# Layer front in another order, a second PSUM tile, y rows ahead of parameters, keys' gain folded, idle turns of TensorE

## The diff under test

The second tile of a layer gets PSUM of its own, so its rows are transposed ahead of the first projection. In ScalarE's order the rounding comes ahead of the heads' roots, and the latents' rows ahead of the next squares. In the second layer the first three tiles are completed and the first two normalized ahead of the loop, and the last tile's sum moves in between the heads' squares and norms. GpSimd asks for the first three pairs of y rows before the parameters. The keys' gain on their first 64 columns is multiplied into the queries' gain, so that keys take one product there instead of two. TensorE transposes the identity into an unused part of PSUM, 30 to 60 times in a row, at six places (awake).

```diff
--- before.py
+++ after.py
@@ -301,6 +301,9 @@
         def psb(i):
             return ps[:, i, :]
 
+        def front_ps(t):
+            return ps.rearrange("p a b -> p (a b)")[:, 5 * 512:7 * 512] if t == 1 else psb(0)
+
         def bank(i):
             return ps[:, i // 2, (i % 2) * 512:(i % 2 + 1) * 512]
 
@@ -644,6 +647,11 @@
             pe.transpose(psb(3)[:, 0:2 * KD], T[0:2 * KD, 0:P], ident[0:2 * KD, 0:2 * KD]).then_inc(S("c_tr"), 1)
             pe.wait_ge(S("c_sb"), 2)
 
+            def awake(b, n):
+
+                for _ in range(n):
+                    pe.transpose(bank(b)[:, 256:256 + P], ident[:, :], ident[:, :])
+
             def half_turn(h, pair):
 
                 pe.wait_ge(S("half_acc"), last_op[h * KD + KD - 1] + 1)
@@ -664,10 +672,10 @@
                 def rows_up(t):
 
                     pe.wait_ge(S("h_tok"), at("h_tok", l, t + 1))
-                    if t:
-                        pe.wait_ge(S("hT_tile"), at("hT_tile", l, t))
+                    if t >= 2:
+                        pe.wait_ge(S("hT_tile"), at("hT_tile", l, 1 if t == 2 else t))
                     for k in range(KD):
-                        last = pe.transpose(psb(0)[:, k * P:(k + 1) * P], htok[t % 2][:, k * P:(k + 1) * P], ident[:, :])
+                        last = pe.transpose(front_ps(t)[:, k * P:(k + 1) * P], htok[t % 2][:, k * P:(k + 1) * P], ident[:, :])
                     last.then_inc(S("h_tr"), 1)
 
                 def project(t):
@@ -733,9 +741,14 @@
                     last = pe.transpose(bank(7)[:, c * P:(c + 1) * P], mod_first[:, c * P:(c + 1) * P], ident[:, :])
                 last.then_inc(S("mc_tr"), 1)
                 if l:
+                    pe.wait_ge(S("x_new"), at("x_new", l - 1, 1))
+                    awake(3, 30)
                     rows_up(0)
+                    awake(3, 20)
+                rows_up(1)
+                awake(3, 30)
                 for i in range(AT + 1):
-                    if i + 1 < AT:
+                    if 2 <= i + 1 < AT:
                         rows_up(i + 1)
                     if i < AT:
                         project(i)
@@ -997,6 +1010,7 @@
                 last.then_inc(S("route_ps"), 1)
 
 
+                awake(3, 45)
                 pe.wait_ge(S("route"), at("route", l, 1))
                 rank = psb(2)[:, 0:(NT + 1) * NE].rearrange("p (t e) -> p t e", e=NE)
                 mm(rank, tri[:, :], r_any[:, 0:NT + 1, :], start=True, stop=False)
@@ -1006,6 +1020,7 @@
                 last.then_inc(S("route_ps"), 1)
 
                 nb = expert_blocks(W(l))
+                awake(3, 55)
                 pe.wait_ge(S("route"), at("route", l, 2))
                 for i in range(2 * NT):
                     k, t = i // NT, i % NT
@@ -1045,6 +1060,7 @@
                         last = pe.transpose(psb(1)[:, 512 + k * P:512 + (k + 1) * P], rows[:, k, :], ident[:, :])
                     last.then_inc(S("aT_ps"), 1)
 
+                awake(3, 60)
                 pe.wait_ge(S("route"), at("route", l, 4))
                 gather_T(0, 0)
                 for b in range(3):
@@ -1129,14 +1145,14 @@
                     act.wait_ge(S("h_tr"), at("h_tr", l, t + 1))
                     act.wait_ge(S("hcol"), l + 1)
                     for k in range(KD):
-                        o = psb(0)[:, k * P:(k + 1) * P]
+                        o = front_ps(t)[:, k * P:(k + 1) * P]
                         last = act_f(o, o, ACT.Identity, scale=scale1[:, v, k:k + 1], bias=shift1[:, v, k:k + 1])
                     last.then_inc(S("h_aff"), 1)
 
                 def modulated_hi(t):
 
                     act.wait_ge(S("h_aff"), at("h_aff", l, t + 1))
-                    act_f(hH[:, :, t * P:(t + 1) * P], psb(0).rearrange("p (k t) -> p k t", k=KD), ACT.Copy).then_inc(S("hT_hi"), 1)
+                    act_f(hH[:, :, t * P:(t + 1) * P], front_ps(t).rearrange("p (k t) -> p k t", k=KD), ACT.Copy).then_inc(S("hT_hi"), 1)
 
                 def latent_squares(t):
 
@@ -1213,22 +1229,26 @@
                 else:
                     for i in range(len(KVQ_SPLIT)):
                         projection_hi(i)
-                for i in range(-3 if l else -1, AT + 2):
+                    act_f(srt[:, 2 * AT - 1:2 * AT], ident[:, 0:1], ACT.Sqrt)
+                    for t in range(2):
+                        squares(t)
+                        root(t)
+                for i in range(-1, AT + 2):
                     if 0 <= i + 1 < AT:
                         modulated(i + 1)
+                    if 0 <= i + 1 < AT:
+                        modulated_hi(i + 1)
                     if 0 <= i - 2 < AT:
                         head_roots(i - 2)
-                    if 0 <= i + 1 < AT:
-                        modulated_hi(i + 1)
-                    if (0 if l else 2) <= i + 2 < AT:
-                        squares(i + 2)
                     if 0 <= i - 1 < AT:
                         latent_rows(i - 1)
+                    if 2 <= i + 2 < AT:
+                        squares(i + 2)
                     if 0 <= i < AT:
                         latent_squares(i)
                     if 0 <= i - 1 < AT:
                         queries_out(i - 1)
-                    if (0 if l else 2) <= i + 2 < AT:
+                    if 2 <= i + 2 < AT:
                         root(i + 2)
                     if 0 <= i < AT:
                         latent_roots(i)
@@ -1546,7 +1566,7 @@
                         last = stt(to_k(scale1[:, v, :]), cols_[:, 2:4, :, v], 1.0, to_k(gain1), ALU.add, ALU.mult)
                     last.then_inc(S("hcol"), 1)
 
-                def summed(t, m):
+                def weighted(t, m):
 
                     v = 0 if t < LT else 1
                     p = YPAIR[t]
@@ -1554,7 +1574,10 @@
                     dve.wait_ge(S(f"yg{p}"), at(f"yg{p}", m, 32 * YTURN[t]))
                     link(tt(y0, y0, y1, ALU.add))
                     link(tt(y0, y0, grow[:, v, :], ALU.mult))
-                    tt(x_t[:, t, :], x_t[:, t, :], y0, ALU.add).then_inc(S("x_new"), 1)
+
+                def summed(t):
+
+                    tt(x_t[:, t, :], x_t[:, t, :], yg[YPAIR[t]][0], ALU.add).then_inc(S("x_new"), 1)
 
                 def mean_eps(t):
 
@@ -1571,7 +1594,7 @@
 
                     tok = slice(t * P, (t + 1) * P)
                     dve.wait_ge(S("hT_hi"), at("hT_hi", l, t + 1))
-                    tt(hL[:, :, tok], psb(0).rearrange("p (k t) -> p k t", k=KD), hH[:, :, tok].bitcast(F32), ALU.subtract)\
+                    tt(hL[:, :, tok], front_ps(t).rearrange("p (k t) -> p k t", k=KD), hH[:, :, tok].bitcast(F32), ALU.subtract)\
                         .then_inc(S("hT_tile"), 1)
 
                 def latent_eps(t):
@@ -1612,10 +1635,15 @@
                         dve.wait_ge(S("g_scaled"), at("g_scaled", l, 1))
                     dve.wait_ge(S("t_hrt"), at("t_hrt", l, t + 1))
                     link(dve.reciprocal(rsq[t % 2][:, 0:n], rsq[t % 2][:, 0:n]))
-                    r = raw[t % RB].rearrange("p s h e -> p (s h) e")[:, 0:n, :]
-                    link(tt(r, r, rsq[t % 2][:, 0:n, None].to_broadcast([P, n, QK]), ALU.mult))
-                    for s in range(n // H):
-                        last = tt(qk[:, t, s], raw[t % RB][:, s], g_qk[:, s:s + 1, :].to_broadcast([P, H, QK]), ALU.mult)
+                    of_head = [rsq[t % 2][:, s * H:(s + 1) * H, None].to_broadcast([P, H, QK]) for s in range(2)]
+                    link(tt(qk[:, t, 0], raw[t % RB][:, 0], of_head[0], ALU.mult))
+                    kr = qk[:, t, 0, :, NOPE:QK]
+                    if n > H:
+                        tt(raw[t % RB][:, 1], raw[t % RB][:, 1], of_head[1], ALU.mult)
+                    last = tt(kr, kr, g_qk[:, 0:1, NOPE:QK].to_broadcast([P, H, ROPE]), ALU.mult)
+                    if n > H:
+                        link(last)
+                        last = tt(qk[:, t, 1], raw[t % RB][:, 1], g_qk[:, 1:2, :].to_broadcast([P, H, QK]), ALU.mult)
                     last.then_inc(S("t_gain"), 1)
 
                 if l:
@@ -1643,22 +1671,36 @@
                     for i in range(len(KVQ_SPLIT)):
                         projection_lo(i)
                     mod_columns()
-                for i in range(-3 if l else -1, AT + 2):
+                    weighted(0, l - 1)
+                    summed(0)
+                    weighted(1, l - 1)
+                    mean_eps(0)
+                    summed(1)
+                    normed(0)
+                    weighted(2, l - 1)
+                    mean_eps(1)
+                    summed(2)
+                    normed(1)
+                for i in range(-1, AT + 2):
                     if 0 <= i - 2 < AT:
                         head_squares(i - 2)
+                        if l and i == 2:
+                            weighted(AT - 1, l - 1)
+                            summed(AT - 1)
                         head_norms(i - 2)
                     if 0 <= i + 1 < AT:
                         modulated_lo(i + 1)
```

(20 more changed lines are left out.)

## What the kernel has to compute

```python
for i in range(DEPTH):                        # DEPTH = 2
    h = modulate(rms_norm(x, norm1_g[i]), m[:, 0], m[:, 1])      # the front
    p = h @ w_in[i]                                              # its first 416 columns: latents of k/v and q
    ckv = rms_norm(p[..., KV_OFF:KR_OFF], kv_a_norm_g)           # 128 wide
    cq = rms_norm(p[..., Q_OFF:CONV_OFF], q_a_norm_g)            # 256 wide
    k = rope(rms_norm(concat(k_nope(ckv @ w_ukv), k_rope), k_norm_g))     # 8 heads x (64 + 32); rope on the last 32
    q = rope(rms_norm(cq @ w_uq, q_norm_g))
    s = q @ k.T * ATTN_SCALE                  # then softmax, values, three other branches, gates, w_o
    x = x + m[:, 2] * mix
    h2 = modulate(rms_norm(x, norm2_g[i]), m[:, 3], m[:, 4])
    x = x + m[:, 5] * grouped_moe(h2, router_w, router_b, w1[i], w3[i], w2[i])   # top 2 of 16 experts
```

## The kernel as it stood

| what | value |
|---|---|
| time, median of 3 runs | 2396.21 us (2395.26 to 2396.95) |
| the profiled execution's own time | 2398.87 us |
| its span | 2397.1 us |
| TensorE busy (matmuls) | 2098.9 us, 88% |
| VectorE busy | 1379.0 us, 58% |
| ScalarE busy | 993.3 us, 41% |
| GpSimd busy | 367.8 us, 15% |
| chain that ended last: TensorE / VectorE / DMA / ScalarE / issue | 73% / 10% / 7% / 5% / 4% |
| TensorE's granted clock, 1320 to 1340 us (experts) | 1.00 of full speed |
| the same, 1380 to 1400 us (between the layers) | 0.50 |
| the same, 2100 to 2120 us and 2120 to 2140 us (routing of the second layer) | 0.80 and 0.50 |

### Its profile

How to read it: one execution, slowest core, us unless ns; L and a number is a source line. 1 busy time by engine, 2 the same in 40 slices (tenths; PEclk the granted TensorE clock), 3 DMA queues, 4 the chain that set the end, 5 groups by cost and what they waited for, 6 DMA issues and landing times.

```text
span 2397.1 us, 27863 instructions
## 1 busy us (share of the span) xinstructions
PE 2098.9 (88%) x10243; PEld 1687.2 (70%) x10243; DVE 1379.0 (58%) x1486; ACT 993.3 (41%) x1289; POOL 367.8 (15%) x398
## 2 busy tenths in 40 slices
PE   4879999899979999967999846999899989859994
PEld 2656787788768887856878634568788767748883
DVE  2655545756765433266888657553334454459895
ACT  3645412211211122225878655452322222338883
POOL 3200000000000001002555413000000000005453
PEclk7979999999989999977999967899999999879997
DMA  7020044444654232119999551102323343259994
GB/s 270 1 62 1 18 145 121 122 119 128 189 168 145 58 119 81 35 73 332 386 362 380 187 196 36 42 1 75 101 75 101 97 119 102 87 206 364 371 376 154
DMA packets 247396, 359.96 MB, mean 150 GB/s; under 512 B 22529, under 2 KB 180481, under 8 KB 245761
## 3 DMA queue, kind: packets, MB, share of 16 engines
q1 hardware_dynamic: 219776, 297.65, 38.1%
q0 software_dynamic: 22336, 42.07, 5.2%
q10 hardware_dynamic: 5184, 18.88, 2.0%
HBM read 354.23 MB, written 36.78 MB: 163 GB/s over the span
## 4 chain that ended last, share of the span: by engine, by line
PE 73%; DVE 10%; DMA 7%; ACT 5%; issue 4%; SPq 1%; POOL 0%; ACTq 0%; DVEq 0%; POOLq 0%
PE ps L636 32%; PE ps L626 17%; PE ps L638 8%; PE ps L849 3%; DMA RING<-in_moe_w 3%; DMA MGZ<-in_mod_w 2%; PE ps L1023 2%; PE ps L711 1%; PE ps L808 1%; PE ps L833 1%; PE ps L834 1%; PE ps L835 1%; DVE WS L1669 1%; PE ps L990 1%; PE ps L797 1%
## 5 line engine op out<-in xcount | busy, mean ns | idle before, releaser
L636 PE MATMUL ps<-HTH,WS 128*128 128x512 f32 x1664 | 585.9, 399 | 30.4 <-DVE WS L1669 12.2
L636 PEld LDWEIGHTS ps<-HTH,WS 128*128 128x128 f32 x1664 | 315.8, 190 | 109.1 <-issue 15.2
L636 PE MATMUL ps<-HTL,WS 128*128 128x512 f32 x832 | 329.6, 396 | 0.0
L626 PE MATMUL ps<-HTH,MGH 128*128 128x512 f32 x1000 | 281.7, 405 | 11.5 <-DVE MGH L2027 11.3
L1249 ACT ACTIVATE WS<-RAWB 128x1024 fp32r<-128x1024 f32 (+1 forms) x128 | 162.7, 1272 | 288.3 <-PE ps L638 95.9
L1669 DVE TENSOR_TENSOR WS<-RAWB,WS 128x1024 fp32r<-128x1024 f32 (+1 forms) x128 | 190.6, 1489 | 153.4 <-ACT WS L1249 153.1
L626 PE MATMUL ps<-HTL,MGH 128*128 128x512 f32 x800 | 231.6, 402 | 9.4 <-DVE HTL L2037 9.4
L638 PE MATMUL ps<-HTH,WS 128*128 128x256 f32 x832 | 235.3, 283 | 0.0
L626 PEld LDWEIGHTS ps<-HTH,MGH 128*128 128x128 f32 x1000 | 189.5, 194 | 53.8 <-DVE MGH L2027 7.7
L1464 ACT ACTIVATE HTH<-RING 128x2048 fp32r<-128x2048 f32 x100 | 191.1, 1911 | 77.5 <-DMA RING<-in_moe_w 59.4
L636 PE MATMUL ps<-BRH,WS 128*128 128x512 f32 x512 | 183.0, 396 | 17.3 <-DVE BRL L1815 13.7
(11 more groups left out here) (329 smaller groups left out, 3697.9 us busy)
## 6 DMA issues: line engine op xcount, KB each, us to landing
RING<-in_moe_w SPq DMA_DIRECT2D x300, 512.0 KB
RAWB<-in_w_in SPq DMA_DIRECT2D x112, 512.0 KB, 4.3
MGZ<-in_mod_w SPq DMA_DIRECT2D x80, 512.0 KB, 4.1
RAWB<-in_w_branch SPq DMA_DIRECT2D x64, 256.0 KB, 4.8
MGZ<-y_rows POOLq DMA_DIRECT2D x20, 512.0 KB, 6.5
RAWB<-in_w_o SPq DMA_DIRECT2D x16, 512.0 KB, 3.7
HTF<-in_mod_w SPq DMA_DIRECT2D x6, 1024.0 KB
h_rows<-BR ACTq DMA_DIRECT2D x10, 512.0 KB, 2.6
```

What stands on the lines that cost most here:

```text
L626: last = mm(out, a, b, start=(first and i == 0), stop=(stop and i == 2))
L636: last = mm(psb(pair)[:, 0:SEQ], a[:, k0 + k, :], b[:, k, 0:SEQ], start=go, stop=end)
```

## Measured

New time over old: 0.9955, so close to no change.

| what | before | after |
|---|---|---|
| time, median of 7 runs | 2396.41 us (2394.26 to 2402.69) | 2386.52 us (2383.14 to 2391.93) |
| ratio, with its 95% interval | | 0.9955 (0.9942 to 0.9969) |
| span of the profiled execution | 2397.1 us | 2388.3 us |
| TensorE busy | 2098.9 us | 2142.1 us |
| VectorE busy | 1379.0 us | 1373.4 us |

The kernel became 10 us faster, 0.45%. The profiled execution of after took 2390.06 us, 3.5 us above the median of its runs.

What follows compares the result with a forecast made beforehand. No engine was taken as full: a chain of waits from DMA to VectorE, ScalarE and TensorE, tile after tile, bounds it. Terms 6 + 4 + 9 + 1 + 1 + 4 = 25 us, cut to 20, gave 2376 us, range 2365 to 2390.

Steps and rivals of the forecast that it cites:

- The y rows come 6 us sooner: Between the layers: y reads asked for ahead of parameters start some 5 us earlier; minus 6 us for first sum of x.
- The second tile no longer holds up the first projection, 2 us in each layer: Both fronts: the second tile no longer waits for the first to leave PSUM before the first projection; minus 2 us each.
- Squares leave the way of the latents' rows, 3 us in the first layer and 6 in the second: Both fronts: ScalarE's squares no longer precede latents' rows, nor wait there for x in the second; minus 3 and 6 us.
- The shorter key norms, 0.5 us at each end: The keys' norms become shorter, giving 0.5 us at each end.
- Turns of the fronts, 1 us net: Fronts: idle turns run past what they fill, plus 2 us in all, and give back about 3 us in warm projections.
- Turns of the routings, 4 us in all: Before ranks and block table: turns hardly delay; small matmuls, gather's transposes and first expert block run warm; about 2 us per layer.

## Review

### Why the kernel gained 10 us, and the forecast was 20

**Main cause.** The largest gain is in the second layer's front, which became 8.5 us shorter (120.1 to 111.6 us, from the last expert's rows to the sixth tile's heads' squares). About half of the 10 us is one move in GpSimd's order: with the parameters put back ahead of the y rows, the front took 115.5 us and the kernel 2394.8 us (ratio 0.9977, against 0.9955 for the whole change). The rest goes with the new order of the tiles and with idle turns in the fronts, by the medians: without any turn the kernel took 2394.5 us (0.9986), without those of the routings alone 2389.2 us (0.9957), and with turns of the fronts alone, in the old order, 2396.9 us (0.9994). These intervals, of 0.13 to 0.17% to either side, leave the sizes open, and the traces do not show why the turns should need the new order: they shortened the fronts by 3.0 us in the old one (84.5 to 82.9 and 120.1 to 118.7) and by 2.2 us in the new one (83.9 to 84.0 and 113.9 to 111.6).

The 8.5 us are not the whole account of the two profiles. At the end of the first layer's experts the changed kernel was 5.8 us ahead, mostly in places that the change does not touch, and behind the second attention it lost 5.9 us again up to its end. The two nearly cancel; no run shows what made the first.

**Where the rest went.** Behind the second attention the changed kernel lost 5.2 us (748.2 to 753.4 us to the last experts). 2.8 us of that are lost in the branches, at two short waits of TensorE, where no instruction was changed. The clock there, in the changed kernel (stretch in us; its length; busy us and instructions of TensorE's products, its weight loads, VectorE, ScalarE and GpSimd; granted clock; DMA share; GB/s):

```profile
1696.20:1701.20 5.00, 2.73 (x12) 1.91 (x11) 4.38 (x6) 3.31 (x5) 0.00 (x0) 0.95 0.12 17
1701.20:1706.20 5.00, 5.00 (x18) 3.95 (x17) 0.00 (x0) 0.00 (x0) 0.00 (x0) 0.70 1.09 296
...
1716.20:1721.20 5.00, 2.49 (x6) 2.02 (x7) 4.79 (x8) 1.65 (x3) 0.00 (x0) 0.66 0.60 157
1721.20:1726.20 5.00, 5.00 (x17) 3.98 (x16) 2.86 (x5) 0.88 (x2) 0.00 (x0) 0.66 0.00 0
```

And in the kernel before, at the same work:

```profile
1711.00:1716.00 5.00, 2.72 (x12) 1.94 (x11) 4.30 (x5) 3.23 (x5) 0.00 (x0) 1.00 0.13 18
1716.00:1721.00 5.00, 5.00 (x24) 4.13 (x23) 0.00 (x0) 1.08 (x2) 0.00 (x0) 1.00 1.07 293
...
1731.00:1736.00 5.00, 4.17 (x13) 3.30 (x14) 4.69 (x9) 1.37 (x3) 0.00 (x0) 0.73 0.48 141
1736.00:1741.00 5.00, 5.00 (x22) 4.10 (x21) 1.32 (x3) 2.36 (x3) 0.00 (x0) 0.93 0.00 0
```

The same first wait, with TensorE busy for 2.7 of 5 us, left the clock at 1.00 before and took it to 0.70 after. All six profiled kernels with turns in the fronts took 424.5 or 424.6 us from the second attention's last exponential to the last gated product, and the two without (before, and the changed kernel with no turns) 421.7 and 421.8 us. One of the six is the kernel before with nothing but turns in its fronts, so the loss goes with these turns and not with the new order. That TensorE's clock is lower where the 2.8 us are lost is shown; why it falls in the one group of kernels and not in the other is not. Of the other 2.4 us, 1.4 are the experts' first long product (24 matrices on the chain), which took 7.29 us at a mean granted clock of 0.78 and not 5.90 us at 1.00; the remaining 1.0 us is not followed up.

Point by point, as the forecast had it:

- *The y rows come 6 us sooner.* Right in kind, too large: the first sum came 3.7 us sooner, counted from the last expert's rows, and putting the parameters back lengthened the front by 3.9 us. The request was to start 5 us sooner; counted in that way it started 8.2 us behind those rows instead of 10.8, 2.6 us sooner, since the last scatter took 5.79 us to land beside the weights' loads.
- *The second tile no longer holds up the first projection, 2 us in each layer.* Held in the first layer: from the first modulation to the first projection 7.3 us before (41.46 to 48.80), 5.3 after (39.98 to 45.30). In the second layer, from the first completed x to the first projection, 14.6 us became 13.7, so 0.9 us. The hold itself did shrink: the projection began 3.3 us after the first low part before, and 1.1 us after it now, which the last 30 turns took. But the first x came to its modulation in 7.4 us and not 6.1, although a table load of 1.28 us had left that way. VectorE now works on the second tile's sum ahead of the first tile's normalization, and ScalarE takes the second tile's root (1393.73 us) ahead of the first modulation (1393.84 us), whose transposes had ended at 1392.60. No run puts that order back.
- *Squares leave the way of the latents' rows, 3 us in the first layer and 6 in the second.* This is the step that failed. The squares left, but the same edit of ScalarE's order put the heads' roots behind the rounding, and VectorE does the heads' norms ahead of the next low part and the next normalization. The latents of the first two tiles were 2.5 and 3.5 us ahead in the first front, counted from the first modulation; those of the other four 0.5 us, and the front as a whole gained 0.4 us. With the roots put back alone it took 81.2 us instead of 84.0, and the second front 108.3 instead of 111.6; at the fourth tile of the first, 1.0 us was the rounding and 1.6 us a projection that ran at a granted clock of 1.00 and not 0.72. In the second front the last tile's sum, 3.7 us of VectorE, also came to stand ahead of a low part: with it put back alone that front took 109.2 us.
- *The shorter key norms, 0.5 us at each end.* 0.3 us: at the end of the first front the norms' products took 3.6 us before and 3.3 after.
- *Turns of the fronts, 1 us net.* Undersized if the medians are taken: the kernel without turns is 5 us slower than the one that lacks only those of the routings (2394.5 and 2389.2 us). Their intervals overlap slightly.
- *Turns of the routings, 4 us in all.* None that can be measured: 0.9957 without them, 0.9955 with them. They filled the waits and kept full clock, as was said, and were shorter than reckoned (45 and 55 turns took 5.13 and 6.20 us, not 6.2 and 7.5). In the second layer they brought the routing's table 2.6 us sooner, but behind it TensorE waits for rows and for the first expert's weights, which land 7.88 us after their request, and the clock falls to 0.70 as the experts begin.

The range, 2365 to 2390 us, held the median; the likeliest time, 2376 us, was 10 us too low, mostly for the third and the last of these points and for the loss behind the second attention. That the terms, 25 us in all, were cut to 20 was luck: the reason given, that VectorE is nearly full in the second front, does not hold, as it was busy 75 of 120 us there in the kernel before.

The Trainium skill says in "TensorE: Matmul & The Clock Gate" (Part 1: The HAM clock gate) that the array's clock is gated by how busy the engine has been, with a half and a full state only. By that rule both kernels' falls behind waits are what is expected, and the trace agrees: 0.50 in the idle stretch between the layers, 1.00 in the experts.

### What to carry to other kernels

Ask first for what the chain waits for: small loads with a wait behind them, in front of a large load on the same queue, cost their landing (7.33 us here, of which the order of the requests gave back about 4). When one step of an in-order engine is moved forward, look at what it moved past: here 1 us won by one exchange was paid back by the next. Filling an engine's wait with idle turns gave nothing measurable here where the work behind them still had to wait for its data; look at the clock where the real work begins, not where the turns run. Turns can also go with a loss far behind them: follow the trace to its end before counting what they gave.

### What the runs showed of the hardware

TensorE's clock can differ in code that nobody touched, and nearly 3 us with it (421.7 and 424.5 us over the same work): the same wait of 2.3 us in 5 left it at 1.00 in one kernel and took it to 0.70 in another.

A VectorE operation became more than twice as long beside GpSimd: the normalization of 128x1024 took 0.75 us in most tiles, and 1.65 us in the fifth tile of the first front after the change (from 76.54 us), while GpSimd's rotation ran (from 75.15 us). Before it had taken 1.12 us there, where it started 0.7 us into GpSimd's second product and not 0.2. The Trainium skill says in "SBUF — State Buffer" (SBUF: two separate sides) that the two engines share a pair of ports that one of them holds for a whole instruction while the other blocks. The trace agrees in kind: the normalization ended 0.5 us after GpSimd's second product had ended, both after the change (78.2 and 77.6 us) and before it (81.1 and 80.6 us). It does not show the block for the whole of an instruction the other way: GpSimd's third product is shown from 77.7 us on, while the normalization still ran.
